# A transformer pair on one core: the forget gate's weights in buffers of their own, weight splits moved forward, two score pairs moved back

## The edit

The forget gate's weights get buffers of their own (`fg_raw`, `fg_hi`, `fg_lo`, laid over the start of `colw`), and the three-buffer rotation counts full steps only (`rank`). The load of the forget gate's weights waits for the columns that `colw` has held so far. The splits of `fg` and of the step behind it (dq1) are done after the norm that stands ahead of the attention; those of dk1 and fq0 on ScalarE in the two halves of dk0. On VectorE the low part of dk1 is done in the second half of dk0, behind that slot's work. The first two score pairs move from slots 6 and 8 to 8 and 10, their transposes from 9 and 12 to 11 and 13.

```diff
+    FG_COLS = sum(n < start_of["fg"] for n in col_step)
-    S_AT = {6: 0, 8: 1, 12: 2, 14: 3, 16: 4, 18: 5, 20: 6, 22: 7}
-    T_AT = {9: 0, 12: 1, 15: 2, 17: 3, 19: 4, ...}
+    S_AT = {8: 0, 10: 1, 12: 2, 14: 3, 16: 4, 18: 5, 20: 6, 22: 7}
+    T_AT = {11: 0, 13: 1, 15: 2, 17: 3, 19: 4, ...}
...
+        arena = ExitStack()
+        fg_raw = sb("fg_raw", [P, KB, 8], F32, arena)
+        fg_hi = sb("fg_hi", [P, KB, 8], F32R, arena)
+        fg_lo = sb("fg_lo", [P, KB, 8], F32R, arena)
+        arena.close()
         colw = sb("colw", [P, 2, D])
...
+        def rank(n):
+            return n - (n > FG)
+        def step_at(r):
+            return r + (r >= FG)
+        def weights(n):
+            if n == FG:
+                return fg_hi[:, :, :], fg_lo[:, :, :]
+            return (w[:, rank(n) % NHL, 0:steps[n].kts, 0:steps[n].cols] for w in (w_hi, w_lo))
...
@@ SyncE, loads
-                if n - NRAW >= NAT:
-                    sp.wait_ge(S("lo_ready"), n - NRAW - NAT + 1)
+                if n == FG:
+                    sp.wait_ge(S("col_sum"), FG_COLS)
+                elif n - NRAW >= NAT:
+                    sp.wait_ge(S("lo_ready"), step_at(rank(n) - NRAW) - NAT + 1)
@@ ScalarE, split_hi
-                if n - NHL >= NAT:
-                    wait_step(act, n - NHL)
+                if n != FG and n - NHL >= NAT:
+                    wait_step(act, step_at(rank(n) - NHL))
@@ ScalarE, in the loop over steps and halves
-                    if n == I0 and nb == 0:
-                        split_hi(n + 2)
-                    if split_late(n) and split_late(n + 1) and nb == 1:
+                    if n == I0 + 1:
+                        split_hi(n + 3 + nb)
+                    if split_late(n) and split_late(n + 1) and n > FG and nb == 1:
                         split_hi(n + 3)
...
                 if s.kind == "dn" and s.j == 3 and s.last:
                     x_norm(2)
+                    split_hi(FG)
+                    split_hi(FG + 1)
@@ VectorE, in the loop over steps and halves
-                    if n == I0 + 1 and nb == LO_NB:
-                        split_lo(n + 2)
...
-                    if split_late(n) and n != I0 + 1 and nb == LO_NB:
+                    if split_late(n) and n > FG and nb == LO_NB:
                         split_lo(n + 2)
+                    if n == I0 + 1 and nb == LO_NB:
+                        split_lo(n + 3)
...
                     final_norm()
+                    split_lo(FG)
+                    split_lo(FG + 1)
```

More of the change, by code:

```diff
@@ L239, in build @@
     SETTLE_AT = {start_of["gs"] + 2: "M4", U0 + 6: "M1", G0 + 5: "M1"}
-    S_AT = {6: 0, 8: 1, 12: 2, 14: 3, 16: 4, 18: 5, 20: 6, 22: 7}
-    T_AT = {9: 0, 12: 1, 15: 2, 17: 3, 19: 4, 20: 5, 21: 6, 22: 7, 23: 8, 24: 9, 25: 10, 26: 11}
+    S_AT = {8: 0, 10: 1, 12: 2, 14: 3, 16: 4, 18: 5, 20: 6, 22: 7}
+    T_AT = {11: 0, 13: 1, 15: 2, 17: 3, 19: 4, 20: 5, 21: 6, 22: 7, 23: 8, 24: 9, 25: 10, 26: 11}
     PV_AT = {20: (0,), 21: (1,), 22: (2,), 23: (3,), 25: (4, 5), 26: (6, 7), 27: (8, 9), 28: (10, 11)}
@@ L419, in raw_of @@
                 return first_w[:, :, :]
-            return raw[:, (n - 1) % NRAW, 0:steps[n].kts, 0:steps[n].cols]
+            if n == FG:
+                return fg_raw[:, :, :]
+            return raw[:, (rank(n) - 1) % NRAW, 0:steps[n].kts, 0:steps[n].cols]
         def raw_name(n):
-            return f"raw_in{(n - 1) % NRAW}" if n else "first_in"
+            if n == FG:
+                return "fg_in"
+            return f"raw_in{(rank(n) - 1) % NRAW}" if n else "first_in"
         def wait_raw(eng, n):
-            eng.wait_ge(S(raw_name(n)), 16 * ((n - 1) // NRAW + 1) if n else 16)
+            eng.wait_ge(S(raw_name(n)), 16 * ((rank(n) - 1) // NRAW + 1) if n and n != FG else 16)
         N_FIRST = 7
@@ L715, in split_hi @@
             def split_hi(n):
-                s = steps[n]
                 wait_raw(act, n)
-                if n - NHL >= NAT:
-                    wait_step(act, n - NHL)
-                act.activation(w_hi[:, n % NHL, 0:s.kts, 0:s.cols], raw_of(n), ACT.Copy)\
+                if n != FG and n - NHL >= NAT:
+                    wait_step(act, step_at(rank(n) - NHL))
+                hi, _ = weights(n)
+                act.activation(hi, raw_of(n), ACT.Copy)\
                    .then_inc(S("hi_ready"), 1)
@@ L1131, in product_part @@
                 x_hi, x_lo = (gxh[:, i, :], gxl[:, i, :]) if n in LATE else (H[:, s.kt0 + kt, :], L[:, s.kt0 + kt, :])
-                wh, wl = w_hi[:, n % NHL, kt, 0:s.cols], w_lo[:, n % NHL, kt, 0:s.cols]
+                wh, wl = (w[:, kt, :] for w in weights(n))
                 if s.tokens_out:
@@ L1158, in settle @@
                 for _ in range(N_SETTLE):
-                    pe.matmul(BANK[name][0:NARROW, 0:T], w_hi[:, n % NHL, 0, 0:NARROW], uh[:, 0, :], start=True, stop=True)
+                    pe.matmul(BANK[name][0:NARROW, 0:T], w_hi[:, rank(n) % NHL, 0, 0:NARROW], uh[:, 0, :], start=True, stop=True)
             def products(n, nb):
@@ L1400, in split_lo @@
             def split_lo(n):
-                s = steps[n]
                 dve.wait_ge(S("hi_ready"), n - NAT + 1)
-                hi, lo = (w[:, n % NHL, 0:s.kts, 0:s.cols] for w in (w_hi, w_lo))
+                hi, lo = weights(n)
                 dve.tensor_tensor(lo, raw_of(n), hi.bitcast(F32), ALU.subtract).then_inc(S("lo_ready"), 1)
```

## The program it belongs to

```python
h = _modulate(x, ln1_g, sh1, sc1)
u = h @ w_in                                     # 1024 x 3080
fq, fk, fv, fg, dq, dk, dv = jnp.split(u, splits, axis=-1)   # fg: 8 columns, all others 512
fq, fk = _rms(heads(fq), ...), _rms(heads(fk), ...)          # 8 heads of 64
log_f = jax.nn.log_sigmoid(fg + b_f)
cum = jnp.cumsum(log_f)
fox_out = softmax(fq @ fk.T * scale + cum_t - cum_s, causal) @ fv
dq, dk = _rms(...), _rms(...)                                # 4 heads x 2 x 64
p = softmax(q1 @ k1.T * scale + alibi) - lam * softmax(q2 @ k2.T * scale + alibi)
diff_out = _rms(p @ dv) * (1 - lam_init)
x = x + g1 * (concat(fox_out, diff_out) @ w_out)
```

## Where the time went without the edit

| | before |
|---|---|
| median of runs | 924.53 us |
| range of runs | 924.36 to 926.34 us |
| span of the profiled execution | 920.9 us |
| TensorE busy | 890.8 us (97%) |
| VectorE busy | 679.2 us (74%) |
| ScalarE busy | 542.1 us (59%) |
| GpSimd busy | 290.6 us (32%) |

### Its profile

How to read it: one execution, slowest core, us unless ns; L and a number is a source line. 1 busy time by engine, 2 the same in 40 slices (tenths; PEclk the granted TensorE clock), 3 DMA queues, 4 the chain that set the end, 5 groups by cost and what they waited for, 6 DMA issues and landing times.

```text
span 920.9 us, 17831 instructions
## 1 busy us (share of the span) xinstructions
PE 890.8 (97%) x7390; PEld 858.8 (93%) x7390; DVE 679.2 (74%) x870; ACT 542.1 (59%) x840; POOL 290.6 (32%) x266
## 2 busy tenths in 40 slices
PE   5999999999999999999999999988999999999998
PEld 5899999999999999999999999977888989999998
DVE  5988997888686868768888767678995587755442
ACT  4467666556877864477556444567687674544431
POOL 5600003543467821176754111120003552112100
PEclk9999999999999999999999999999999999999999
DMA  8754556666676778854888887423233449755560
GB/s 364 293 215 167 192 174 242 230 229 229 230 300 226 258 275 304 288 199 142 308 309 283 304 318 286 162 92 138 93 137 122 154 151 332 273 205 174 175 226 23
DMA packets 36112, 203.02 MB, mean 220 GB/s; under 512 B 4928, under 2 KB 6080, under 8 KB 17216
## 3 DMA queue, kind: packets, MB, share of 16 engines
q1 hardware_dynamic: 36032, 201.89, 60.9%
HBM read 200.82 MB, written 1.05 MB: 219 GB/s over the span
## 4 chain that ended last, share of the span: by engine, by line
PE 65%; issue 13%; DVE 12%; ACT 5%; POOL 4%; DMA 1%; SPq 0%; POOLq 0%; ACTq 0%; DVEq 0%
PE acc L1145 58%; ACT w_hi L721 2%; DVE ada_w L1463 2%; DVE w_lo L1405 2%; DVE cv L1608 2%; POOL rt L618 1%; POOL ul L624 1%; DMA ada_w<-in_ada_tiles 1%; PE m L1228 1%; DVE qk L1709 1%; DVE fr L1429 1%; POOL maps L665 1%; PE acc L1110 1%; DVE maps L1703 1%; DVE rt L1704 1%
## 5 line engine op out<-in xcount | busy, mean ns | idle before, releaser
L1405 DVE TENSOR_TENSOR w_lo<-raw,w_hi 128x2048 fp32r<-128x2048 f32 x141 | 324.5, 2302 | 130.1 <-ACT w_hi L721 130.1
L1145 PE MATMUL acc<-uh,w_hi 128*128 128x256 f32 x1320 | 374.3, 284 | 4.2 <-POOL ul L624 2.1
L1145 PE MATMUL acc<-ul,w_hi 128*128 128x256 f32 x1320 | 367.4, 278 | 0.0
L1145 PE MATMUL acc<-uh,w_lo 128*128 128x256 f32 x1320 | 367.4, 278 | 0.0
L721 ACT ACTIVATE w_hi<-raw 128x2048 fp32r<-128x2048 f32 x141 | 266.3, 1888 | 77.4 <-PE acc L1145 77.4
L1145 PEld LDWEIGHTS acc<-uh,w_hi 128*128 128x128 f32 x1320 | 250.0, 189 | 10.8 <-issue 5.4
L1145 PEld LDWEIGHTS acc<-ul,w_hi 128*128 128x128 f32 x1320 | 249.6, 189 | 0.4 <-issue 0.2
L1145 PEld LDWEIGHTS acc<-uh,w_lo 128*128 128x128 f32 x1320 | 249.6, 189 | 0.0
L1145 PE MATMUL acc<-hidh,w_hi 128*128 128x256 f32 x432 | 119.2, 276 | 0.0
L1145 PE MATMUL acc<-hidl,w_hi 128*128 128x256 f32 x432 | 119.2, 276 | 0.0
L1145 PE MATMUL acc<-hidh,w_lo 128*128 128x256 f32 x432 | 119.2, 276 | 0.0
(11 more groups left out here) (368 smaller groups left out, 1579.1 us busy)
## 6 DMA issues: line engine op xcount, KB each, us to landing
raw<-in_tiles SPq DMA_DIRECT2D x137, 1024.0 KB, 5.5
colw<-in_ada_cols SPq DMA_DIRECT2D x80, 512.0 KB, 5.3
ada_w<-in_ada_tiles SPq DMA_DIRECT2D x8, 1024.0 KB, 17.2
raw<-in_rest SPq DMA_DIRECT2D x4, 768.0 KB, 5.2
cact<-in_c_rows SPq DMA_DIRECT2D x2, 512.0 KB, 4.3
xT<-in_x SPq DMA_DIRECT2D x1, 1024.0 KB, 7.4
first_w<-in_tiles SPq DMA_DIRECT2D x1, 1024.0 KB, 17.2
out<-xT SPq DMA_DIRECT2D x8, 128.0 KB, 3.7
```

Of the source, the lines that this page charges most:

```text
L1145: ins = pe.matmul(o, l, r, start=(s.k == 0 and i == 0 and not j), stop=(s.last and i == s.kts - 1 and j == 2))
L1405: dve.tensor_tensor(lo, raw_of(n), hi.bitcast(F32), ALU.subtract).then_inc(S("lo_ready"), 1)
```

## Measured

About level: a run takes 0.23% more time than it did.

The kernel became slower by about a quarter of a per cent: a median of 926.16 us (923.94 to 927.79, 20 runs) against 923.78 us (921.27 to 926.34, 20 runs) before, a ratio of 1.0023 with a 95% interval of 1.0014 to 1.0033.

What follows compares the result with a forecast made beforehand. The prediction took TensorE to be held back at the attention's start by waits behind a ScalarE and VectorE chain; 2.5 us plus up to 1 us, less about half a microsecond, made 3 us: 921.5 us, range 917.5 to 925.5 us.

Steps and rivals of the forecast that it cites:

- 2.5 us from the score wait: Start of the attention: TensorE's 2.5 us wait for normalized queries and keys before the first score product should go, saving 2.5 us.
- About half a microsecond of new crowding: Softmax of the first two score pairs crowds towards the third, where VectorE has little room: about half a microsecond lost.
- The way to a slower kernel: Attention: VectorE idles for the later first pair, then does both softmaxes late; 2.7 us net loss, 927.2 us; chance 0.15.
- VectorE's 2.29 us leave the loaded stretch: Attention start: the low-part split moves into the pause behind the norm; shorter VectorE work or the gate's wait gives up to 1 us.
- The wait for the squares (1.9 us) stays: Attention start: TensorE's 1.9 us wait for ScalarE's squares stays, as the second normalization hardly comes sooner.

## Afterwards

### Why the prediction was wrong

The prediction was 921.5 us, some 3 us below the 924.53 us from which it started; the kernel took 926.16 us and is slower by 0.23%.

**The main cause.** Moving the first two score pairs two half steps back leaves VectorE without work at the start of the attention, and from there on the attention's length hangs on VectorE's work. VectorE waits for 5.7 us until TensorE comes to the first pair, and for 2.6 us more because ScalarE scales the second pair ahead of the forget gate's sums; its waits grow from 9.6 to 12.8 us, and the stage, from the first product of the attention to the first of the output projection, from 111.07 to 114.25 us. The chain that ended last runs through VectorE from the first pair on (46.8 of 59.8 us). With the two pairs put back and all moved splits kept, the kernel took 0.9996 times the time of before (0.9986 to 1.0006); with the pairs moved alone and no split moved, 1.0041 times (1.0027 to 1.0054). A lower clock does not explain that difference: among executions of equal mean granted clock the changed kernel is 2.0 to 2.5 us slower than the one with the pairs put back.

**The step that failed: "2.5 us from the score wait".** TensorE's wait for the first normalized queries and keys did go, as forecast. But the prediction counted it as time of the kernel, with no other reason than that TensorE stands idle in it, and TensorE's 97% of the span is none either. The Trainium skill says in "Perfetto Trace Analysis", section "Identifying the Most-Contended Engine", that the busy share of matrix products is not a good measure of how close TensorE is to its roofline, the peak rate. The trace agrees: in the changed kernel TensorE is busy throughout from 600 to 610 us and from 617.2 to 620.5 us, with 88 instructions in the 10 us of the one and 17 in the 3.3 us of the other.

What the runs showed in its place is that TensorE had this time to spare. In the kernel before, VectorE waited for TensorE for only 0.5 us at slot 8, so TensorE could bring it no more than about that by coming sooner. With the score pairs moved alone, the 2.5 us wait went and a wait of 1.9 us for low parts of weights, which VectorE writes behind the same queries and keys, took its place. With the pairs late and both splits of dk0 put behind the squares, TensorE began the pair of slot 8 at 625.76 us instead of 629.79 us before, of which some 0.9 us is the pair that it did not do in slot 6; and the kernel took 1.0001 times the time of before. In the changed kernel TensorE later waited for VectorE's softmaxes instead (2.3 and 1.3 us, before the transposes).

**"About half a microsecond of new crowding".** This is the same error from the other side, and a size: the empty time and the late work of VectorE cost more than all that was gained; its waits in the stage grew by 3.2 us. The way to a slower kernel was described as it came, VectorE idle until the later first pair and then late with both, at 927.2 us; it got a chance of 0.15, while it was the main case. The row that should have weighed more was in view: VectorE at 8.86 of 10 us in the stretch in which its first pair's work would be taken away.

**"VectorE's 2.29 us leave the loaded stretch".** Right in place, wrong in worth. The low part of dq1's weights did move into the pause behind the norm. But what followed it on VectorE waits for ScalarE's root, and that came only 0.97 us sooner: the first normalization starts at 613.80 us instead of 614.77 us, with VectorE idle for 3.6 us ahead of it. The second starts at 619.18 us instead of 619.30 us. With the scores in their old place the moved splits bring no gain in the median that can be measured (0.9996). With the later scores they seem to soften the loss, from 1.0041 to 1.0023, but these two intervals overlap.

**"The wait for the squares (1.9 us) stays".** It did not stay: its longest piece grew from 1.7 to 2.8 us. ScalarE's split of dk1, which stood behind the squares of dk0's second half, now stands ahead of them, with 1.89 us. This was legible in the diff (the split moved from the second half into the first) and was passed over. Behind that wait TensorE's granted clock was 0.50 from 617.2 to 620.5 us. Both make TensorE come later to the first score pair, and so lengthen VectorE's wait there: with both splits put behind the squares and the scores left late, that wait fell from 5.7 to 2.7 us and the kernel took 1.0001 times the time of before (0.9992 to 1.0009). So the loss has two halves that meet in one wait: the pair's later slot, and TensorE's later arrival at it. Without the first, the second costs nothing: with the pairs put back, the 2.8 us wait and a half clock were there and the kernel was not slower. The pairs put back together with the splits behind the squares were not run.

**What stays open.** The wait for the squares and the half clock behind it were not taken apart; only their sum is shown. Between the changed kernel and the one with the splits behind the squares, TensorE's place in its order shifts by 2.0 us up to the squares and by 3.5 us some 20 products further on, so the clock's part looks like 1.5 us in those two executions.

The mean granted clocks of the executions give a hint of more. The changed kernel has 0.994 to 0.998, the kernel before 0.996 to 1.000. At 0.996 the kernel before took 924.72 us in the mean, the changed one 925.81 us, and the one with the pairs put back 923.43 us; at 0.998 it was 923.39, 924.32 and 921.87 us. Read this way, the later scores cost some 2.4 us at either clock, and the moved splits gain over 1 us, which a lower clock takes back: over all executions it is 0.9962 with the pairs put back and 0.9978 before. Some of these means are of two executions, and no run held the clock fixed.

### What to carry to other kernels

Where a stage runs through several engines in order, look for the engine on which the chain that ended last lies, and count its waits, not those of the engine with the highest share over the whole kernel: here TensorE had the 97%, but from slot 8 on the chain of the changed kernel lay on VectorE, and moving the score pairs, which VectorE works on, moved the time. That an engine's waits add up to the difference of two kernels proves nothing by itself, as any engine with the same work shows nearly that. Moving a producer later, so that another engine need not wait for its inputs, pays only if the consumer has other work in the meantime. Before a step is moved ahead on an engine that works in order, read what then stands behind it.

### What the runs showed of the hardware

TensorE's clock falls in short stretches of a kernel in which TensorE is busy for 97% of the span by the page of the profile. Windows of the changed kernel, the wait for the squares and a stretch soon behind it:

```profile
612.90:616.00 3.10, 0.33 (x4) 0.05 (x1) 2.10 (x4) 3.07 (x6) 0.00 (x0) 1.00 0.46 193
617.20:620.50 3.30, 3.30 (x17) 2.59 (x16) 3.14 (x3) 1.92 (x3) 0.00 (x0) 0.50 0.18 25
```

After 3.10 us with 0.33 us of work the granted clock is 0.50 (1.2 of 2.4 GHz) while TensorE has work again: 17 products in 3.30 us, where the kernel before, at 1.00, did 32 in the 4.00 us from 615 us. The Trainium skill says in "TensorE: Matmul & The Clock Gate", section "Part 1: The HAM clock gate", that the gate has these two states and is set by how busy TensorE has been recently. The trace agrees, with 0.50 behind the wait.

It is not the same in every execution. In the kernel before, and in the one with the splits behind the squares, TensorE is at the same steps from 750 us on, with 1.49 and 1.43 us busy in the 2.80 us ahead. Of the kernel before:

```profile
752.80:756.20 3.40, 3.40 (x32) 3.40 (x31) 2.46 (x3) 3.39 (x6) 1.25 (x2) 1.00 0.50 210
```

Of the one with the splits behind the squares:

```profile
752.80:756.20 3.40, 3.40 (x16) 3.40 (x17) 2.46 (x4) 3.21 (x6) 1.09 (x2) 0.50 0.59 246
```

One did 32 products at full clock, the other 16 at half. Such a stretch costs the time of about 16 products at full clock, by estimate some 1.7 us (3.40 us x 16 / 32), against 2.4 us for the whole effect measured here. It lowers the mean granted clock of an execution by about 0.002 (3.4 us x 0.5 / 921 us), and executions of one kernel differ by that: of the 27 of the kernel before that ran beside the experiments, the twenty at 0.998 took 923.39 us in the mean, and the five at 0.996 took 924.72 us. A stage is better compared by its own rows than by one execution's total.
